# Eight-core decoder trunk: squares and sums ahead of weight halvings, no adaLN dots in D, Sqrt's table ahead, ones multiplied in gaps

## The chip, the cores and the metric

One Trainium2 chip, all 8 NeuronCores. The cores exchange nothing: each computes its own 64 of the 512 output rows, with the halo rows that they need. The time is the device time of the slowest core in microseconds, from one launch of the program.

## What is computed

A decoder trunk of two layers, in float32. Cut to what matters here:

```python
for l in range(DEPTH):
    mod = (silu(c) @ ada_w[l] + ada_b[l])              # adaLN: six vectors of 1024
    sh1, sc1, g1, sh2, sc2, g2 = jnp.split(mod, 6, axis=-1)
    h = rms_norm(x, norm1_w[l]) * (1 + sc1) + sh1
    q, k, v, z, gates = jnp.split(h @ w_in[l], [...], axis=-1)
    y_attn = sliding_window_attention(rope(q), rope(k), v, sinks)
    y_sgu = spatial_gating(gelu(z), ...)
    gate_a, gate_b = jnp.split(sigmoid(gates), 2, axis=-1)
    x = x + g1 * ((gate_a * (y_sgu @ proj_a[l]) + gate_b * (y_attn @ proj_b[l])) @ w_out[l])
    h2 = rms_norm(x, norm2_w[l]) * (1 + sc2) + sh2
    x = x + g2 * conv_ffn(h2, ...)                     # gate, causal conv, silu, * up, down
return rms_norm(x, final_norm_w)
```

## The kernel before, in words

Activations lie transposed: 128 partitions of features by columns of sequence positions. With its halo a core has 324 columns at the start of layer 0, 196 in layer 0's mixers, 194 and 66 in layer 1, and 64 at the end.

**Weights** come as 134 blocks of 1 MB (0.75 MB for the last third of a D product), in the order in which they are used. Each is a block of 256 output columns. The order of the work is a list of users, one for each block or norm: RMS, NORM, KV, ZV x4, U x4, Q x4, then MIX and GA in turn x4, GB x4, PA x4, PB x4, O x4, RMS, NORM, G and UP in turn x11, D x4 (three blocks each), and so for each layer, with one norm more at the end. Every engine walks this list in the function of its own block, so an engine's order is the order of the code. SyncE issues all large loads in one queue: a block may be loaded when the block that held its slot before is done (`w_done`). There are 5 slots at first, and more of them when other tiles are no longer used.

**Halved weights.** In KV, ZV, G, UP and D of layer 0 and KV, ZV of layer 1, a float32 weight is split in two float32r parts, high and low. ScalarE writes the high part (`hi`, L793, an ACTIVATE Copy at L802), three blocks ahead of TensorE; VectorE writes the low part (`lo`, L970, a subtraction at L976), two blocks ahead. All others (`plain`, L648, and `by_rows`, L668) multiply in float32.

**adaLN.** The product of silu(c) with 12 groups of 1024 x 1024 weights is made by VectorE: 80 tiles of 128 x 1024 (512 KB each) come through a ring of 6 buffers, and each is a multiply and sum, a "dot" (`ada_dot`, L982, recorded at L986). `ADA_DOTS` and `ADA_DOTS_DOWN` say how many dots are put behind each block's `lo`. A tile's load stands in SyncE's queue ahead of a weight block, and waits until the dot of six tiles before is done (L534).

**A norm.** O and D add their product to X (L1190, VectorE). ScalarE squares the two new tiles of X (`squares`, L804, recorded at L808), VectorE adds the squares of the first six tiles (`add_square`, L989, called from `late`, L1224), and the user RMS has TensorE multiply them with a tile of ones: the sum (L712) and the last two tiles of squares (L714, L715). ScalarE takes the root (L833; Sqrt is in another table than the functions before it), VectorE the reciprocal (L1101), then VectorE and ScalarE scale, shift and split tile by tile (L1009, L1042, L1050, L844, L847), and TensorE begins the next product with the first tile. The norm ahead of G in layer 0 is called norm 1 below, that ahead of KV in layer 1 norm 2, that ahead of G in layer 1 norm 3, and the last one norm 4.

**Order around the change.** ScalarE's loop at L930 and VectorE's at L1294 do, for each user `u`: the results of the user before (`consume(last)`), the halvings ahead, and what is put off (`late`). On ScalarE, after O or D the first `hi` comes ahead of the squares:

```python
soon = last is not None and (last.kind in ("RMS", "NORM") or last.kind == "G" and last.l == 0)
```

On VectorE, `lo(ahead[0])` comes ahead of `late(last)`, so ahead of the squares' additions. At D3 of layer 0, VectorE halves D3's last block and the first two of layer 1 (KV and ZV0) ahead of its last update of X.

**Attention** is spread over the users from Q2 to PA3: in each, VectorE masks one unit's scores (L1246 to L1253), makes the dots, and normalises the unit before (L1259, L1262), which TensorE transposes (L597) some 2 us after the next user has begun. PB's results are multiplied and added into M by VectorE (L1172, L1175), and O reads M: its first block needs the last of M's eight tiles for its last two steps.

Of the kernel before, what the change touches and what calls it, by code (L numbers as in the profile page):

```python
# [55 lines left out]
def rows_of(n):  # L56
# [40 lines left out]
RING, SPLIT, ADA_RING = 5, 4, 6  # L97
HI_AHEAD, LO_AHEAD = 3, 2
UNITS = [DT * len(q) for q in Q_ROWS]

HALVED = (("KV", "ZV", "G", "UP", "D"), ("KV", "ZV"))
ADA_DOTS = {"ZV": (2, 3, 3, 3), "U": (1,) * 4, "Q": (1,) * 4, "GA": (3,) * 4, "GB": (3,) * 4, "PA": (3, 2, 3, 2),
            "PB": (1, 2, 1, 2), "O": (1,) * 4, "UP": (0, 1) * 5 + (0,)}
ADA_DOTS_DOWN = (2, 1, 1)

# [9 lines left out]
def schedule():  # L117
# [5 lines left out]
    def add(kind, l, i, parts=0, kts=(DT,)):  # L123
        mine = []
        for n in range(parts):
            mine.append(len(blocks))
            blocks.append((l, kind, i * parts + n if parts > 1 else i, kts[n % len(kts)]))
            dots = 0
            if l == 0 and kind == "D" and i < 3:
                dots = ADA_DOTS_DOWN[n]  # L130
            elif l == 0 and kind in ADA_DOTS:
                dots = ADA_DOTS[kind][i]
            for _ in range(dots):
                tiles.append(len(blocks) - 1 + LO_AHEAD)
        users.append(User(kind, l, i, mine))
        if parts:
            add_sums(l)
# [111 lines left out]
def trunk_kernel(nc, x, positions, consts, cols, cond, weights, ada0, ada, sinks, ln, mixw, mixb, out):  # L249
# [136 lines left out]
    WSC = at("WSC", [P, DT], F32)  # L386
    EPSC = at("EPSC", [P, 1], F32)
    MX = at("MX", [P, 2, 2], F32)
    NMX = at("NMX", [P, 2, 2], F32)
# [30 lines left out]
    with ExitStack() as ctx:  # L420
# [130 lines left out]
        def _(pe):  # L551
# [116 lines left out]
            def by_rows(u, src, c0, ready, before):  # L668
# [3 lines left out]
                for b in u.blocks:  # L672
# [11 lines left out]
                    done += kt  # L684

            def never(k):
                pass
# [4 lines left out]
            for u in users:  # L692
# [10 lines left out]
                if u.kind == "RMS":  # L703
                    n = COLS_X - norm_start(i)
                    if i == 0:

                        for k in range(DT - 2):
                            pe.wait_ge(sq_ready, k + 1)
                            mm(PS[:, 2 * s, 0:n], ONES[:], SQ[:, k % 2, 0:n], start=k == 0, stop=False).then_inc(sq_added, 1)
                    else:  # L710
                        pe.wait_ge(sq_added, (DT - 2) * (i + 1))
                        mm(PS[:, 2 * s, 0:n], ONES[:], ACC[:, 0:n], start=True, stop=False)  # L712
                    pe.wait_ge(sq_ready, DT * (i + 1))
                    mm(PS[:, 2 * s, 0:n], ONES[:], SQ[:, 0, 0:n], start=False, stop=False)  # L714
                    mm(PS[:, 2 * s, 0:n], ONES[:], SQ[:, 1, 0:n], start=False, stop=True).then_inc(aux_done, 1)  # L715
                elif u.kind == "KV":
                    b = u.blocks[0]
# [72 lines left out]
        def _(act):  # L790
# [36 lines left out]
            def consume(u):  # L827
# [37 lines left out]
                elif u.kind in ("O", "D"):  # L865
                    wait_freed(act, u)
                    for k in (2 * i, 2 * i + 1):
                        squares(2 * l + (1 if u.kind == "O" else 2), k)
                elif u.kind == "G":
                    wait_result(act, u)  # L870
# [64 lines left out]
            for u in users + [None]:  # L935
# [4 lines left out]
                ahead = parts_ahead(u, HI_AHEAD)  # L940
                soon = last is not None and (last.kind in ("RMS", "NORM") or last.kind == "G" and last.l == 0)
                if soon and last is not users[0]:
# [22 lines left out]
        def _(dve):  # L965
# [317 lines left out]
            for n, j in enumerate(first_dots):  # L1283
                if n == ADA_FIRST * DT - 4:
                    consume(users[0])
                if n == ADA_FIRST * DT - 2:
# [5 lines left out]
                                       accum_out=ADA_SUM[:, j:j + 1]).then_inc(ada0_sum, 1)  # L1292
            last, older = None, None
            for u in users + [None]:  # L1294
# [10 lines left out]
                for w in steps[:1]:  # L1305
                    if w < UNITS[u.l]:
                        mask_and_max(u.l, w)
                for b in ahead[:1]:
                    lo(b)
                for x in (older, last):  # L1310
                    if x is not None and put_off(x) == (x is older):
                        late(x)
# [159 lines left out]
```

## Time and profile before

| what | before |
|---|---|
| runs (us) | 681.65, 683.42, 683.86; median 683.42 |
| the profiled execution (us) | 682.96 |
| its span, slowest core (core 5) | 681.1 |
| spans of the eight cores | 671.6 to 681.1 |
| granted clock of the cores, mean | 0.946 to 0.958 |
| busy: TensorE, VectorE, ScalarE | 85%, 60%, 34% |
| read from HBM | 196.18 MB, 288 GB/s over the span |
| chain that ended last | PE 77%, DMA 7%, issue 7%, DVE 4%, SPq 3%, ACT 2% |

The page is of core 5, and its times count from the start of its span; 1.9 us of the execution's time lie outside the span. TensorE's busy share says little alone: ask in which stretches it waits, and for whom. The clock of TensorE is granted at 1.0 or 0.5 of its full speed.

### The profile page before, as it was taken

To read this page: it belongs to the slowest core of one execution; us is meant where nothing else is said; L and a number is where in the kernel's file an instruction comes from. 1 tells how busy PE (TensorE), PEld (TensorE's weight loads), DVE (VectorE), ACT (ScalarE), POOL (GpSimd) and SP (SyncE) were. 2 spreads that over 40 slices of the span, in tenths; PEclk is the share of its full clock that TensorE was granted. 3 is DMA by queue.
4 is the path that set the end of the run, shared out by engine and by line. 5 is a ranking of instruction groups with operands and counts; after the bars stand their busy time and mean duration, and the time that the engine had idled before them with its cause. 6 is when DMAs were issued, how large, how long until landed. Compare 5 with 4: busy or idle time off the path is not lost.

```text
span 681.1 us, 14604 instructions; the slowest of 8 cores (671.6 to 681.1 us)
## 1 busy us (share of the span) xinstructions
PE 579.1 (85%) x6220; PEld 548.9 (81%) x6220; DVE 411.5 (60%) x907; ACT 230.0 (34%) x481; POOL 14.8 (2%) x30
## 2 busy tenths in 40 slices
PE   0419999999999999599999989959978867598695
PEld 0219999988889999499999989949966667587695
DVE  2788747788768554889888699876254301322112
ACT  1437121134322001476766363364223300132211
POOL 0000001021000000000000100000001000000000
PEclk9959999999999999789999989978999988898989
DMA  7999999987899999447777999999599999889940
GB/s 239 323 333 311 339 290 344 321 269 252 257 329 344 342 321 338 164 163 270 258 242 239 283 346 343 313 346 350 191 324 334 336 356 323 321 267 331 343 176 16
DMA packets 36096, 197.38 MB, mean 290 GB/s; under 512 B 5056, under 2 KB 5440, under 8 KB 19520
## 3 DMA queue, kind: packets, MB, share of 16 engines
q1 hardware_dynamic: 35600, 195.89, 86.1%
q8 instruction: 49, 0.80, 0.5%
q10 hardware_dynamic: 432, 0.56, 0.4%
q14 instruction: 15, 0.12, 0.1%
HBM read 196.18 MB, written 0.26 MB: 288 GB/s over the span
## 4 chain that ended last, share of the span: by engine, by line
PE 77%; DMA 7%; issue 7%; DVE 4%; SPq 3%; ACT 2%; ACTq 0%; DVEq 0%
PE PS L660 33%; PE PS L640 14%; DMA WS<-weights 7%; PE PS L641 6%; PE PS L678 6%; SPq L515 3%; PE PS L744 3%; PE PS L745 3%; PE PS L746 3%; PE PS L586 3%; PE PS L613 2%; PE PS L757 2%; PE PS L597 1%; DVE WL L976 1%; PE PS L731 1%
## 5 line engine op out<-in xcount | busy, mean ns | idle before, releaser
L660 PE MATMUL PS<-HF,WS 128*64 128x66 f32 (+1 forms) x2240 | 152.5, 253 | 17.5 <-issue 15.4
L660 PEld LDWEIGHTS PS<-HF,WS 128*64 128x64 f32 (+1 forms) x2240 | 143.7, 154 | 28.5 <-issue 26.5
L802 ACT ACTIVATE WH<-WS 128x2048 fp32r<-128x2048 f32 (+1 forms) x44 | 82.2, 1873 | 92.4 <-DMA WS<-weights 92.3
L986 DVE CUSTOM_DVE_ANT_0 ADA<-ADA,COND 128x1024 f32<-128x1024 f32 x80 | 95.7, 1222 | 27.9 <-DMA ADA<-ada 27.4
L640 PE MATMUL PS<-H,WH 128*128 128x392 f32 x352 | 104.9, 369 | 4.2 <-DVE H L1050 4.2
L976 DVE TENSOR_TENSOR WL<-WS,WH 128x2048 fp32r<-128x2048 f32 (+1 forms) x44 | 98.1, 2234 | 0.1
L641 PE MATMUL PS<-H,WL 128*128 128x196 f32 x352 | 90.0, 256 | 0.0
L640 PEld LDWEIGHTS PS<-H,WH 128*128 128x128 f32 x352 | 67.6, 192 | 4.6 <-issue 4.6
L641 PEld LDWEIGHTS PS<-H,WL 128*128 128x128 f32 x352 | 68.8, 195 | 0.0
L640 PE MATMUL PS<-FF,WH 128*128 128x388 f32 x176 | 52.6, 370 | 2.8 <-issue 2.8
L895 ACT ACTIVATE SM<-SM,NMX 128x257 f32<-128x257 f32 (+2 forms) x48 | 22.4, 468 | 90.0 <-DVE NMX L1253 90.0
L1204 DVE SCALAR_TENSOR_TENSOR CV<-PS,COL,CV 128x194 f32<-128x194 f32 (+1 forms) x88 | 24.9, 345 | 34.0 <-ACT CV L874 34.0
L744 PE MATMUL PS<-WH,H 128*128 128x256 f32 (+2 forms) x160 | 45.0, 282 | 0.0
L641 PE MATMUL PS<-FF,WL 128*128 128x194 f32 x176 | 44.9, 255 | 0.0
L745 PE MATMUL PS<-WL,H 128*128 128x256 f32 (+2 forms) x160 | 44.9, 280 | 0.0
L746 PE MATMUL PS<-WH,H 128*128 128x256 f32 (+2 forms) x160 | 44.8, 280 | 0.0
L640 PEld LDWEIGHTS PS<-FF,WH 128*128 128x128 f32 x176 | 33.9, 193 | 3.2 <-issue 3.0
L660 PE MATMUL PS<-YA,WS 128*64 128x66 f32 (+1 forms) x384 | 31.2, 273 | 4.2 <-issue 4.2
L641 PEld LDWEIGHTS PS<-FF,WL 128*128 128x128 f32 x176 | 34.6, 196 | 0.0
L660 PEld LDWEIGHTS PS<-YA,WS 128*64 128x64 f32 (+1 forms) x384 | 30.7, 170 | 4.5 <-issue 4.5
L660 PE MATMUL PS<-YS,WS 128*64 128x66 f32 (+1 forms) x384 | 31.8, 266 | 2.9 <-issue 2.9
L660 PE MATMUL PS<-M,WS 128*64 128x66 f32 (+1 forms) x384 | 29.6, 258 | 4.4 <-issue 4.4
(131 smaller groups left out, 793.3 us busy)
## 6 DMA issues: line engine op xcount, KB each, us to landing
WS<-weights SPq DMA_DIRECT2D x126, 1024.0 KB, 11.9
ADA<-ada SPq DMA_DIRECT2D x96, 512.0 KB, 12.9
WS<-weights SPq DMA_DIRECT2D x8, 768.0 KB, 13.7
LN<-ln SPq DMA_DIRECT2D x2, 1024.0 KB, 15.5
X<-x SPq DMA_DIRECT2D x1, 1296.0 KB, 16.2
MIXW<-mixw SPq DMA_DIRECT2D x2, 512.0 KB, 14.8
MIXB<-mixb SPq DMA_DIRECT2D x1, 784.0 KB, 12.2
CST<-consts SPq DMA_DIRECT2D x1, 768.0 KB, 29.5
```

The costliest lines, as they stand in the source:

```text
L640: mm(dst, WH[:, w, k, wc], x2, start=done + k == 0, stop=False)
L641: ins = mm(dst[:, 0, :], WL[w_slot[b]][:, k, wc], x2[:, 0, :], start=False, stop=last)
L660: ins = mm(PS[p0:p0 + width, 2 * u.slot + j, 0:n], WS[w_slot[b]][:, k, c:c + width], src[:, done + k, c0:c0 + n], start=done + k == 0, sto ...
L678: ins = mm(PS[h * OWN:(h + 1) * OWN, 2 * u.slot, 0:P], src[:, done + k, c0:c0 + OWN], WS[w_slot[b]][:, k, h * P:(h + 1) * P], start=done + ...
L744: mm(dst, xh, WH[:, w, k, :], start=k == 0, stop=False)
L745: mm(dst, xh, WL[w_slot[b]][:, k, :], start=False, stop=False)
L746: ins = mm(dst, xl, WH[:, w, k, :], start=False, stop=k == DT - 1)
L802: A(WH[:, piece(b), 0:kt], WS[w_slot[b]][:, 0:kt], ACT.Copy).then_inc(w_hi, 1)
L895: ins = A(c, c, ACT.Exp, bias=NMX[0:q, n % 2, h:h + 1], accum_out=DEN[0:q, n % 2, h:h + 1])
L976: v.tensor_tensor(WL[w_slot[b]][:, 0:kt], WS[w_slot[b]][:, 0:kt], WH[:, piece(b), 0:kt], ALU.subtract).then_inc(w_lo, 1)
L986: v.tensor_tensor_reduce(tile, tile, COND[:], 1.0, 0.0, ALU.mult, ALU.add, accum_out=ADA_SUM[:, n:n + 1]).then_inc(ada_sum, 1)
L1204: ins = v.scalar_tensor_tensor(c, result(u)[:, a, tap:tap + NO[l]], w, c, ALU.mult, ALU.add)
```

## The change

Five things. `squares` of O and D are made by ScalarE ahead of `hi` of the same step, and VectorE adds them (`late`) ahead of `lo`. At D3 of layer 0 VectorE puts off the halvings of KV and ZV0 until after NORM. The dots move: D has none, O and UP together have 8 where they had 9, PB, PA, GB, GA and ZV have more. ScalarE takes the root of a constant after the squares of O1 and D1, which loads Sqrt's table there. TensorE multiplies ones with ones, 6 times ahead of a norm's sum and 14 times behind it (not behind norm 4's).

```diff
+IDLE_SUM, IDLE_NORM = 6, 14
...
-ADA_DOTS = {"ZV": (2, 3, 3, 3), "U": (1,) * 4, "Q": (1,) * 4, "GA": (3,) * 4, "GB": (3,) * 4, "PA": (3, 2, 3, 2),
-            "PB": (1, 2, 1, 2), "O": (1,) * 4, "UP": (0, 1) * 5 + (0,)}
-ADA_DOTS_DOWN = (2, 1, 1)
+ADA_DOTS = {"ZV": (3, 4, 3, 4), "U": (1,) * 4, "Q": (1,) * 4, "GA": (4,) * 4, "GB": (4, 3, 4, 3), "PA": (3, 3, 3, 3),
+            "PB": (2,) * 4, "O": (1, 1, 0, 0), "UP": (0, 1) * 5 + (1,)}
...
+    ROOT = at("ROOT", [P, 1], F32)
...
+            def idle_work(u, count):
+
+                for _ in range(count):
+                    mm(PS[:, 2 * u.slot + 1, 0:P], ONES[:], ONES[:], start=True, stop=True)
...
+                        idle_work(u, IDLE_SUM)
                         pe.wait_ge(sq_added, (DT - 2) * (i + 1))
                         mm(PS[:, 2 * s, 0:n], ONES[:], ACC[:, 0:n], start=True, stop=False)
                     pe.wait_ge(sq_ready, DT * (i + 1))
                     mm(PS[:, 2 * s, 0:n], ONES[:], SQ[:, 0, 0:n], start=False, stop=False)
                     mm(PS[:, 2 * s, 0:n], ONES[:], SQ[:, 1, 0:n], start=False, stop=True).then_inc(aux_done, 1)
+                    if 0 < i < 2 * DEPTH:
+                        idle_work(u, IDLE_NORM)
...
                     for k in (2 * i, 2 * i + 1):
                         squares(2 * l + (1 if u.kind == "O" else 2), k)
+                    if i == 1:
+                        A(ROOT[:], EPSC[:, 0:1], ACT.Sqrt)
...
-                soon = last is not None and (last.kind in ("RMS", "NORM") or last.kind == "G" and last.l == 0)
+                soon = last is not None and (last.kind in ("RMS", "NORM", "O", "D") or last.kind == "G" and last.l == 0)
...
+                summed = last is not None and last.kind in ("O", "D")
+                if summed:
+                    late(last)
+                if u is not None and u.kind == "D" and u.i == DT // 2 - 1 and u.l < DEPTH - 1:
+                    later = [b for b in ahead if blocks[b][0] != u.l]
+                    ahead = [b for b in ahead if blocks[b][0] == u.l]
+                if last is not None and last.kind == "NORM":
+                    for b in later:
+                        lo(b)
+                    later = []
                 for b in ahead[:1]:
                     lo(b)
                 for x in (older, last):
-                    if x is not None and put_off(x) == (x is older):
+                    if x is not None and put_off(x) == (x is older) and not (x is last and summed):
                         late(x)
```

**Place one: VectorE at the end of layer 0.** X<-PS is the update of X by D2 and D3, WL_100 the low part of D3's last block, WL_95 and WL_96 those of KV and ZV0; H_52 is layer 1's input. Before:

```order
L1190 SCALAR_TENSOR_TENSOR X<-PS,MOD,X 128x194 x4
L976 TENSOR_TENSOR WL_100<-WS_85,WH 128x1536
L998 TENSOR_TENSOR ACC<-ACC,SQ 128x194 x2
L976 TENSOR_TENSOR WL_95<-WS_80,WH 128x2048
L976 TENSOR_TENSOR WL_96<-WS_81,WH 128x2048
L1190 SCALAR_TENSOR_TENSOR X<-PS,MOD,X 128x194 x4
L1090 TENSOR_TENSOR MOD<-ADA_SUM,COL 128x8
L1017 SCALAR_TENSOR_TENSOR WSC<-MOD,COL 128x8
L1101 RECIPROCAL RMS<-RMS 128x194
```

Now (line numbers of the changed kernel are 9 higher here; the slots are others, D3's last block is in WL_97, and KV's and ZV0's low parts are WL_98 and WL_99):

```order
L1199 SCALAR_TENSOR_TENSOR X<-PS,MOD,X 128x194 x4
L1007 TENSOR_TENSOR ACC<-ACC,SQ 128x194 x2
L985 TENSOR_TENSOR WL_97<-WS_82,WH 128x1536
L1199 SCALAR_TENSOR_TENSOR X<-PS,MOD,X 128x194 x4
L1026 SCALAR_TENSOR_TENSOR WSC<-MOD,COL 128x8
L1110 RECIPROCAL RMS<-RMS 128x194
```

and behind the norm:

```order
L1061 SCALAR_TENSOR_TENSOR H_52<-NT,MOD,H_52 128x194 x3
L985 TENSOR_TENSOR WL_98<-WS_83,WH 128x2048
L985 TENSOR_TENSOR WL_99<-WS_84,WH 128x2048
L985 TENSOR_TENSOR WL_100<-WS_85,WH 128x2048
L1084 STREAM_SHUFFLE TMP<-PS 128x194
```

Two halvings have left the place ahead of D3's update of X, and stand behind the last tile of the norm.

**Place two: SyncE's queue in layer 0,** from the load of PB1's weights (the first WS row) to that of O2's (the last). Before:

```order
L540 DMA WS_81<-weights 128x2048
L535 DMA ADA<-ada 128x1024 x2
L540 DMA WS_82<-weights 128x2048
L535 DMA ADA<-ada 128x1024
L540 DMA WS_83<-weights 128x2048
L535 DMA ADA<-ada 128x1024 x2
L540 DMA WS_84<-weights 128x2048
L535 DMA ADA<-ada 128x1024
L540 DMA WS_80<-weights 128x2048
L535 DMA ADA<-ada 128x1024 x2
L540 DMA WS_81<-weights 128x2048
```

Now:

```order
L539 DMA WS_81<-weights 128x2048
L534 DMA ADA<-ada 128x1024 x3
L539 DMA WS_82<-weights 128x2048
L534 DMA ADA<-ada 128x1024 x2
L539 DMA WS_83<-weights 128x2048
L534 DMA ADA<-ada 128x1024 x2
L539 DMA WS_84<-weights 128x2048
L534 DMA ADA<-ada 128x1024 x2
L539 DMA WS_80<-weights 128x2048
L534 DMA ADA<-ada 128x1024 x2
L539 DMA WS_81<-weights 128x2048
```

Between the same blocks stand 11 tiles where 8 stood. Counted over the whole queue, 13 tiles more than before stand ahead of the block of O2, and of that of G0 (the tiles of PB's last dots come just ahead of O2's block), 11 more ahead of G1's, and 0 more ahead of layer 1's first.

**Place three: TensorE at norm 1.** Before:

```order
L660 MATMUL PS<-M_60,WS_82 128x196 x16
L712 MATMUL PS<-ACC,ONES 128x196
L714 MATMUL PS<-SQ,ONES 128x196
L715 MATMUL PS<-SQ,ONES 128x196
L640 MATMUL PS<-H_51,WH 128x392
```

Now:

```order
L659 MATMUL PS<-M_60,WS_82 128x196 x16
L688 MATMUL PS<-ONES 128x128 x6
L717 MATMUL PS<-ACC,ONES 128x196
L719 MATMUL PS<-SQ,ONES 128x196
L720 MATMUL PS<-SQ,ONES 128x196
L688 MATMUL PS<-ONES 128x128 x14
L639 MATMUL PS<-H_51,WH 128x392
```

Twenty matmuls of 128 columns stand around the three of the sum.

## Rows read from the trace of the kernel before

**Rows 1.** Stretches: us, busy of five engines, clock, DMA share, GB/s.

```profile
80.00:100.00 20.00, 20.00 (x155) 20.00 (x154) 8.78 (x23) 3.62 (x9) 0.00 (x0) 1.00 1.00 298
124.00:147.00 23.00, 23.00 (x146) 20.28 (x145) 18.74 (x62) 6.07 (x24) 2.30 (x4) 1.00 0.95 317
147.00:181.00 34.00, 34.00 (x241) 29.60 (x240) 27.30 (x83) 12.50 (x51) 4.58 (x8) 1.00 0.79 237
181.00:204.00 23.00, 23.00 (x149) 20.79 (x148) 16.58 (x52) 6.30 (x25) 0.00 (x0) 1.00 0.96 312
204.00:234.00 30.00, 30.00 (x209) 28.23 (x208) 20.76 (x50) 5.35 (x22) 0.00 (x0) 1.00 1.01 343
...
477.00:489.00 12.00, 12.00 (x106) 11.81 (x106) 1.50 (x4) 1.31 (x5) 0.00 (x0) 1.00 0.55 189
489.00:580.00 91.00, 69.88 (x1772) 62.39 (x1772) 30.37 (x125) 19.97 (x76) 2.68 (x6) 0.96 0.97 327
```

**Rows 2.** Timeline around norm 1: start us, us, engine, line, what, idle before.

```profile
257.68 19.23 PE L660 MATMUL PS<-M,WS 128*128 128x196 f32 x115
...
276.98 1.91 ACT L802 ACTIVATE WH<-WS 128x2048 fp32r<-128x2048 f32 x1 [2.63 <-DMA WS<-weights]
...
279.92 0.74 DVE L1190 SCALAR_TENSOR_TENSOR X<-PS,MOD,X 128x196 f32<-128x196 f32 x2
...
281.38 1.02 PE L714 MATMUL PS<-SQ,ONES 128*128 128x196 f32 x2 [0.23 <-ACT SQ L808]
...
287.20 0.66 PE L640 MATMUL PS<-H,WH 128*128 128x392 f32 x1 [4.15 <-DVE H L1050]
```

**Rows 3.** TensorE's groups in 287:292.5, then in 293:300: count, busy, mean ns.

```profile
L640 PE MATMUL PS<-H,WH 128*128 128x392 f32 x10 | 5.5, 588 | 4.2 <-DVE H L1050 4.2
...
L640 PE MATMUL PS<-H,WH 128*128 128x392 f32 x25 | 7.5, 370 | 0.0
```

**Rows 4.** Timeline around norm 2.

```profile
445.93 4.49 DVE L976 TENSOR_TENSOR WL<-WS,WH 128x2048 fp32r<-128x2048 f32 x2
...
447.53 0.25 PE L641 MATMUL PS<-FF,WL 128*128 128x194 f32 x1
...
450.33 1.39 DVE L1190 SCALAR_TENSOR_TENSOR X<-PS,MOD,X 128x194 f32<-128x194 f32 x4
...
461.52 2.28 DVE L976 TENSOR_TENSOR WL<-WS,WH 128x2048 fp32r<-128x2048 f32 x1
...
465.95 0.30 PE L744 MATMUL PS<-WH,H 128*128 128x256 f32 x1
```

**Rows 5.** Timeline at the end of PB and the start of O.

```profile
254.98 1.22 DVE L986 CUSTOM_DVE_ANT_0 ADA<-ADA,COND 128x1024 f32<-128x1024 f32 x1 [0.56 <-DMA ADA<-ada]
...
256.72 0.57 DVE L1175 TENSOR_TENSOR M<-GA,GB 128x392 f32<-128x392 f32 x1
...
255.52 6.80 PE L660 MATMUL PS<-M,WS 128*128 128x196 f32 x40
```

**Rows 6.** Timeline in GA0: VectorE's normalising, then TensorE's transposes that need it.

```profile
149.45 0.15 DVE L1259 RECIPROCAL RDEN<-DEN 68x2 f32<-68x2 f32 x1
...
150.95 0.41 PE L597 MATMUL PS<-CST,SM 68*128 68x68 f32 x4
```

**Rows 7.** A wait of TensorE at D's start, and the stretch around it.

```profile
395.06 0.42 PE L640 MATMUL PS<-FF,WH 128*128 128x388 f32 x1 [2.83 <-issue]
...
380.00:400.00 20.00, 17.17 (x108) 16.97 (x107) 13.25 (x20) 9.43 (x13) 1.98 (x2) 0.91 0.98 321
```

**Rows 8.** Timeline around norm 3.

```profile
587.79 1.16 PE L660 MATMUL PS<-M,WS 128*64 128x66 f32 x33
...
593.07 3.79 PE L660 MATMUL PS<-HF,WS 128*64 128x66 f32 x64 [2.02 <-DVE HF L1042]
```

**Rows 9.** Timeline around norm 4.

```profile
674.80 1.28 ACT L833 ACT_TABLE_LOAD   x1
...
675.10 0.39 PE L715 MATMUL PS<-SQ,ONES 128*128 128x64 f32 x2
```

More of the change, by code:

```diff
@@ L128, in add @@
             dots = 0
-            if l == 0 and kind == "D" and i < 3:
-                dots = ADA_DOTS_DOWN[n]
-            elif l == 0 and kind in ADA_DOTS:
+            if l == 0 and kind in ADA_DOTS:
                 dots = ADA_DOTS[kind][i]
@@ L1292, in _ @@
                                        accum_out=ADA_SUM[:, j:j + 1]).then_inc(ada0_sum, 1)
-            last, older = None, None
+            last, older, later = None, None, []
             for u in users + [None]:
```

## The prediction

> **What bounds the kernel now.** I read the stretches first, since an average over this kernel says little. In layer 0 TensorE is busy in every microsecond of the stretches shown between 80 and 234 us, at full clock, while DMA moves 237 to 343 GB/s; where it reads 343 its share is 1.0, so I take that for full speed [rows 1]. From 489 to 580 TensorE is busy 69.88 of 91 us and DMA has a share of 0.97: there the weights bound. Just ahead, from 477 to 489, DMA has a share of 0.55 and TensorE none idle: the weights' slots are full, and loads wait for TensorE. So whatever is won or lost ahead of 477 shifts the transfers behind it, and reaches the end.
>
> Then the timeline around each norm, where TensorE stands still. At norm 1 the last O matmul starts its run at 257.68 and ends 19.23 us later, at 276.91; X's last update starts at 279.92, the squares' product at 281.38, the next layer's first matmul at 287.20 [rows 2]. At norm 2 D's last matmul ends at 447.78, and X's update starts at 450.33, behind two halvings of 4.49 [rows 4]. After both gaps TensorE runs slow: the same matmul takes 588 ns, later 370 [rows 3].
>
> Last, who waits for the dots. PB's last dot starts at 254.98 when its tile lands, M's last add ends at 257.29, and O's first block, started at 255.52, needs it for its seventh of eight steps: at 255.5 + 12 matmuls of 0.334 = 259.5 [rows 5]. The 0.334 is 19.23 / 115 records, two records a matmul [rows 2]. The margin is 2.2 us.
>
> **The change part by part,** against the profiled execution, 682.96 us (its span 681.1, 1.9 outside it); it lies 0.46 below the median of the runs, within their spread of 2.2. A difference under 0.3% (2.05 us) can't be told from none.
>
> *Dots moved ahead: +4.8.* By the last dot of PB 13 more tiles of 0.524 MB have to be in, at 343 GB/s 1.53 us each: 19.9 us of transfer, in stretches in which TensorE never waits. Room for them is where DMA is not full. Counted by its share: 23 x 0.05 + 34 x 0.21 + 23 x 0.04 = 9.2 us [rows 1]. The last tile is then 19.9 - 9.2 = 10.7 us later, and O waits 10.7 - 2.2 = 8.5. Counted by bytes against 343: 20 x 45 + 23 x 26 + 34 x 106 + 23 x 31 GB/s, together 5.8 MB or 16.9 us; the tile comes 3.0 later, and O waits 0.8. The lower end is set by something else: in GA0, GA1 and GA2 a fourth dot (1.15 us from start to start) stands ahead of the normalising. That starts at 149.45 and takes some 0.75, and the transposes start at 150.95 [rows 6]: 0.75 of room, so 0.4 lost three times, 1.2. Between 1.2 and 8.5 I take the middle, 4.8, since neither way of counting the room is nearer to this stretch. All of it falls on TensorE ahead of norm 1, mostly in O's first block. Behind the waiting dots VectorE's queue holds the normalising, M and the updates of X, and SyncE's queue the next weights. In GB two users have a fourth dot ahead of the normalising too: between 0 and a whole dot (1.2) each; I take 0, since what they lose comes off the wait in O. ZV's three dots more delay nothing that TensorE takes next, 0.
>
> Here a rule of the Trainium skill can be weighed. By "DMA: Bandwidth & Descriptors", section Bandwidth, a core gets about 358 GB/s when both cores of an HBM domain stream. This trace's full stretch has 343. By the page's figure, an estimate, the 13 tiles would need 19.0 instead of 19.9 us and the sum would be 0.9 lower. I keep the row.
>
> *Clock after that wait: +0.9.* A wait of 2.83 us was followed by slow matmuls; in its 20 us the mean clock is 0.91, so 1.8 us were lost [rows 7]. The wait here may be one of that size or several short ones: between 0 and 3.6 (two such), I take half of one.
>
> *Squares and sums first, norm 1: -2.8.* O's last block now ends without a dot or a halving ahead of X's update. From X's start to the product took 281.38 - 279.92 = 1.46, so the product comes some 1.65 after O's end instead of 4.47. ScalarE still has `hi` of G1 ahead of the last squares; its weights landed at 276.98 when O ended at 276.91 [rows 2]. They come later now (11 more tiles), O's end too, and by the 5.7 of the first two terms. Between 0 and -2.8; I take the whole.
>
> *Norm 2: -2.4.* X's update starts at 447.9 instead of 450.33 [rows 4]. The two halvings that it overtakes now come behind the norm: the first starts at 461.52, where one stood already, two of 2.28 end at 466.1, and ZV0 started at 465.95. So +0.15, and the clock can win nothing in KV. D itself has 12 dots less on VectorE and DMA; TensorE was not waiting there, so nothing.
>
> *Ones in the gaps.* A matmul of 128 columns costs 0.334 x 128 / 196 = 0.22 by the rate of [rows 2]: 6 are 1.3, within the 1.65 to 2.2 until the squares are there; 14 are 3.1, within the 4.15 between the sum and the first tile [rows 2]; with some 0.5 less at norm 2 they still fit. With no gap left above 1.3 us I expect full clock: the two products of squares, 0.67 each at half clock, save 0.7 at norm 1 and 0.7 at norm 2. In G0, ten of 16 pairs of matmuls ran slow, 5.5 us for what takes 3.0 [rows 3]; but the tiles come one by one from VectorE and ScalarE, so between 0 and -2.5 I take -1.0.
>
> *Norm 3: -1.1.* The columns are few: O's end to the first G matmul was 593.07 - 588.95. Now 6 ones, the sums and 14 ones end at about 593.7, 0.6 late, but G0's 64 records then run at full speed, 1.9 instead of 3.79 us [rows 8]. G0 ends at 595.6 at best instead of 596.86, and VectorE's tiles may hold it: between +0.6 and -1.3, I take -1.1.
>
> *Norm 4: -0.4.* The sum ended at 675.49 and the table at 676.08 [rows 9]. The table is gone, 0.6; the 6 ones delay the sum by 0.2. At norms 1 and 2 the table ends inside the slow products, and is part of their terms.
>
> **Sum:** 4.8 + 0.9 - 2.8 - 2.4 + 0.15 - 0.7 - 0.7 - 1.0 - 1.1 - 0.4 = -3.25. 682.96 - 3.25 = **679.7 us**.
>
> **Rivals.**
>
> *The extra tiles find room.* The 16.9 us counted by bytes speak for it, since a queue with more in it works without pauses. Only the 1.2 of GA are lost: -9.1 + 0.15 + 1.2 = -7.75, 675.2 us. Against it: VectorE waits for tiles all through PA and PB already.
>
> *They find the least room.* Terms of 8.5 for the wait, 2.7 for the clock (one and a half times the loss of [rows 7]), and -8.95 for the other terms give +2.25, 685.2 us, between no change and slower. For it: 204 to 234 has a share of 1.01, and later stretches take three tiles more.
>
> *The ones find half the clock (slower than before).* They pay only where the clock is full when they start. If O's wait for its last tiles falls close ahead of norm 1, or the small waits of layer 1's O ahead of norm 3, the ones take 0.44 each: 6 and 14 take 2.6 and 6.1. Then the first matmul behind norm 1 comes 10.6 after O's end instead of 10.3 [rows 2], norm 2 is alike, norm 3's G0 ends 4.4 late (4.3 more for the ones than at full clock), norm 4 is 1.0 late: 5.7 + 0.3 + 0.3 + 4.4 + 1.0 = +11.7, 695 us. The point is whether more than some 2 us of idle lie ahead of the ones. In the trace TensorE is busy to the last matmul of O and D at norms 1 and 2, which speaks against it.
>
> *Layer 1 swallows it.* If the transfers bound from norm 2 on without a pause, norm 2's -3.0 never reaches the end: 682.7 us. The share of 0.55 from 477 to 489 speaks against it.
>
> **How the numbers follow.** The forecast has 0.45 (of it 0.37 below 681.4), room for the tiles 0.22, least room 0.20 (half on either side of 685.5), ones at half clock 0.07, swallowed 0.06. Faster by over 0.3%: 0.37 + 0.22 = 0.59. Within: 0.08 + 0.10 + 0.06 = 0.24. Slower: 0.10 + 0.07 = 0.17. The forecast's own range is 677 to 682.5; to hold the time 8 times in 10 the range takes in the first rival below and the second above: 674 to 686.5. The ones at half clock stay outside.
>
> **What would show it.** Right: TensorE idle for 2 to 6 us in O's first block, with VectorE's dots of PB starting as their tiles land; a product of squares within 2 us of O's and D's last matmul; clock 1.0 through norms 1, 2 and 3; ZV0 some 15 us after D's last matmul instead of 18.2; from 489 on the same stretch as before, 3 us earlier. Wrong: O's first block without a wait (then 675), the clock at 0.5 within the ones, a halving of ScalarE that ends behind O's last update of X, or waits of TensorE for transposes in GB, which I costed at nothing.

## The result, and the profile after

The changed kernel takes **710.19 us** (median of ten runs, 708.27 to 712.74) against 683.07 for the kernel before in the same session: ratio **1.041, 95% interval 1.038 to 1.044**. The forecast was 679.7, with a range up to 686.5. The profiled execution took 707.53, 24.6 more than that of before. Medians here are of all executions of a kernel; ratios leave out, by one rule for both kernels, executions in which one die was slowed further, so they can lie some thousandths off the quotient of two medians.

The first view is the spans and clocks of the cores. Half of them have a mean clock near 0.92:

```profile
core 3: 686.9 us, clock 0.963
core 4: 703.7 us, clock 0.918
core 5: 702.0 us, clock 0.923
...
die 0 (median of its cores): 685.0 us, clock 0.964
die 1 (median of its cores): 702.8 us, clock 0.923
```

So there are two losses. Cores at full clock are some 9 us later than before; the others lose 17 more. This is no disturbance of one execution: in all 14 executions that list their cores at least one pair of cores (0 and 1, 2 and 3, 4 and 5, 6 and 7) is at 0.935 or below, 34 pairs of 56. In the profiled execution of before no core was below 0.946.

The stretches of core 5 (columns as in [rows 1]) show when, and below them one stretch of core 1, which stays at full clock:

```profile
60.00:200.00 140.00, 139.16 (x964) 129.61 (x963) 109.49 (x273) 37.17 (x119) 11.13 (x16) 1.00 0.95 315
270.00:280.00 10.00, 9.75 (x41) 9.75 (x42) 3.95 (x9) 0.62 (x2) 0.00 (x0) 0.68 1.02 344
280.00:290.00 10.00, 10.00 (x52) 10.00 (x51) 6.65 (x11) 8.13 (x9) 0.00 (x0) 0.81 0.70 205
300.00:400.00 100.00, 99.94 (x593) 98.74 (x594) 81.08 (x116) 60.50 (x79) 0.00 (x0) 0.81 0.70 209
400.00:440.00 40.00, 40.00 (x243) 40.00 (x242) 30.22 (x37) 21.57 (x24) 2.58 (x2) 0.81 0.99 303
445.00:470.00 25.00, 25.00 (x176) 25.00 (x175) 12.16 (x16) 12.67 (x13) 0.00 (x0) 1.00 0.92 283
```

```profile
300.00:400.00 100.00, 99.48 (x680) 98.51 (x680) 87.14 (x123) 64.18 (x83) 1.33 (x2) 1.00 0.74 238
```

The clock is at 1.00 up to O's wait but for 3.4 us at half from 221 on, falls to half in O's wait, comes back at 276, and from 279 to 443 it is granted at **0.81, a value between the two levels** (1.2 and 2.4 GHz) that the trace of before does not show at all. TensorE is busy throughout, and the FFN's matmuls cost more, though less than the 1.23 of the clock: in 300 to 400 there are 593 records where core 1 has 680, and G and UP take 118.9 us instead of 106.1, 1.12 times as long (table below).

The second loss is O's. The timeline of TensorE in core 1, with its two waits for M inside O's first block; beside it [rows 5] of before had none:

```profile
261.67 2.82 PE L659 MATMUL PS<-M,WS 128*128 128x196 f32 x16
267.01 2.39 PE L659 MATMUL PS<-M,WS 128*128 128x196 f32 x8 [2.53 <-DVE M L1184]
272.46 20.18 PE L659 MATMUL PS<-M,WS 128*128 128x196 f32 x104 [3.06 <-DVE M L1184]
292.48 1.50 PE L688 MATMUL PS<-ONES 128*128 128x128 f32 x12
293.81 0.50 PE L717 MATMUL PS<-ACC,ONES 128*128 128x196 f32 x2
...
294.90 3.29 PE L688 MATMUL PS<-ONES 128*128 128x128 f32 x28
299.22 0.42 PE L639 MATMUL PS<-H,WH 128*128 128x392 f32 x1 [1.03 <-DVE H L1059]
```

And in the chain of core 1 (start us, us, what), from 188 to 270 the only transfers waited for are tiles of adaLN:

```profile
188.75 13.31 DMA ADA<-ada
...
203.35 14.46 DMA ADA<-ada
...
220.35 14.09 DMA ADA<-ada
...
235.72 16.95 DMA ADA<-ada
...
253.96 16.12 DMA ADA<-ada
```

Before O, TensorE's transposes (PS L596) wait for VectorE's normalising, as the waits of core 6 up to 276 say (who, for whom, us in total, times, longest); before has none of them there:

```profile
PE PS L596 <- DVE SM L1271: 4.5, 6, 1.6
PE PS L659 <- DVE M L1184: 3.6, 1, 3.6
```

For all that follows, the marks below are read from TensorE's timeline of each core: O's first matmul, O's end, the first matmul of G, of D, D's end, the first of layer 1, O's end there, the last matmul. They are means over the cores named, so the last differs from the time of the slowest core. The kernels below the changed one are explained in the next section.

```
                                O start | O    norm1 G,UP   D    norm2 to O's end  rest | last
before (8 cores)                  254.4 | 21.4 10.2  106.7  52.9  9.5  131.5       84.5 | 671.1
changed, 4 cores at full clock    260.4 | 30.4  6.7  106.1  51.5  6.6  132.5       86.2 | 680.5
changed, 4 cores with 0.81        261.5 | 30.9  7.0  118.9  54.2  6.6  132.4       86.5 | 697.9
no ones, 4 cores at full clock    261.4 | 29.3  6.8  106.3  52.1  6.6  130.8       83.4 | 676.8
old dots (8)                      254.6 | 21.4  8.1  106.3  53.4  7.3  134.3       86.6 | 671.9
order alone (8)                   253.9 | 21.4  8.7  107.0  53.5  7.1  132.7       84.5 | 668.7
order again, other chip (8)       254.8 | 21.4 10.6  107.2  54.5  7.5  134.3       85.1 | 675.4
dots alone, 4 cores at full clock 259.9 | 29.6  8.3  105.8  52.8  7.0  131.4       84.7 | 679.6
stall O, nothing of the change    253.9 | 30.1  6.9  107.2  53.1  9.6  132.3       86.8 | 679.9
```

### The profile page after: what moved, and what is told of

Read it like the earlier page. It is cut to its first block, busy times and chain, and to the rows that moved or that the text cites. A ratio compares the mean times of both kernels' runs of the same rounds, so it can differ in the third digit from the quotient of the medians.

```text
span 705.7 us, 14868 instructions; the slowest of 8 cores (683.0 to 705.7 us)
## 1 busy us (share of the span) xinstructions
PE 612.7 (87%) x6352; PEld 580.0 (82%) x6352; DVE 413.2 (59%) x907; ACT 230.6 (33%) x485; POOL 15.6 (2%) x30
## 4 chain that ended last, share of the span: by engine, by line
PE 69%; DMA 13%; DVE 7%; issue 6%; SPq 4%; ACT 1%; DVEq 0%; ACTq 0%
PE PS L659 23%; PE PS L639 17%; DMA ADA<-ada 10%; PE PS L640 7%; PE PS L677 6%; SPq L514 3%; DVE ADA L995 3%; PE PS L751 3%; DMA WS<-weights 3%; PE PS L752 3%; PE PS L753 3%; PE PS L585 2%; PE PS L688 1%; PE PS L596 1%; PE PS L612 1%
## 5 line engine op out<-in xcount | busy, mean ns | idle before, releaser
L639 PE MATMUL PS<-H,WH 128*128 128x392 f32 x352 | 118.2, 404 | 0.5 <-DVE H L1059 0.4
L640 PE MATMUL PS<-H,WL 128*128 128x196 f32 x352 | 95.4, 271 | 0.0
L640 PEld LDWEIGHTS PS<-H,WL 128*128 128x128 f32 x352 | 78.5, 223 | 0.0
L639 PEld LDWEIGHTS PS<-H,WH 128*128 128x128 f32 x352 | 76.0, 216 | 1.9 <-DVE H L1059 1.3
L659 PE MATMUL PS<-M,WS 128*64 128x66 f32 (+1 forms) x384 | 35.3, 286 | 10.8 <-DVE M L1184 6.6
L659 PEld LDWEIGHTS PS<-M,WS 128*64 128x64 f32 (+1 forms) x384 | 34.2, 178 | 11.6 <-DVE M L1184 7.2
L815 ACT ACTIVATE SQ<-X 128x324 f32<-128x324 f32 (+4 forms) x40 | 11.9, 337 | 96.0 <-DVE X L1199 89.5
L1199 DVE SCALAR_TENSOR_TENSOR X<-PS,MOD,X 128x194 f32<-128x194 f32 (+3 forms) x40 | 12.4, 360 | 44.3 <-PE PS L570 16.1
```

What stands on the lines that cost most here:

```text
L639: mm(dst, WH[:, w, k, wc], x2, start=done + k == 0, stop=False)
L640: ins = mm(dst[:, 0, :], WL[w_slot[b]][:, k, wc], x2[:, 0, :], start=False, stop=last)
L659: ins = mm(PS[p0:p0 + width, 2 * u.slot + j, 0:n], WS[w_slot[b]][:, k, c:c + width], src[:, done + k, c0:c0 + n], start=done + k == 0, sto ...
```

## The experiments

**Which part does it.** Theory S: O's wait for late tiles, and the clock's return in O, bring the 0.81. Theory W: the ones do. Each kernel differs from the changed one, or from before, as its diff says.

```diff
# old dots: ADA_DOTS, ADA_DOTS_DOWN and their use as before, the rest changed
# dots alone: the kernel before with the changed ADA_DOTS, none in D
# no ones
-IDLE_SUM, IDLE_NORM = 6, 14
+IDLE_SUM, IDLE_NORM = 0, 0
# order alone: both of "old dots" and "no ones"
```

> The changed kernel with the dots where they were before (tables ADA_DOTS and ADA_DOTS_DOWN of the kernel before); order, table load and ones stay. Theory S (stall): late adaLN tiles make O wait, all cores of a die come back from half clock within O in a few us, and the granted clock of that die then is 0.81 for 160 us. Then here O waits for nothing, no core shows 0.81, and the gains at the norms (8.9 by the prediction's terms) are kept: some 674 us, 0.987 of before. Theory W (ones): the twenty ones close the rest that TensorE had between O and the FFN, and that brings the 0.81. Then one die shows 0.81 again and the time is some 674 + 16 = 690 us.

> The kernel before with the new tables of dots and nothing else of the change. S: O waits for some 8 to 10 us in its first blocks, clock 0.5 there, then 0.81 on a die for 160 us: 683 + 8 (what the undisturbed die of the changed kernel lies above before) + 9 (the gains that are not here) + 16 = 716 us. W: the same wait but no 0.81: some 700 us.

> The changed kernel with both counts of ones at 0. S: O's wait and the 0.81 stay, the products of squares run slow again: 710 + 2 to 5 = 712 to 715 us. W: the 0.81 is gone: 710 - 16 + 2 to 5 = 696 to 699 us.

> Old dots, no ones: of the change only squares and sums ahead of halvings, KV's and ZV0's halvings behind the norm, and Sqrt's table ahead. Both theories: no 0.81. By the prediction's terms -2.8 at norm 1, -2.4 and +0.15 at norm 2, -0.6 at norm 4: some 677.5 us, 0.992 of before. If the ones are worth what the prediction gave them (0.7 + 0.7 + 1.0 + 1.1 less 0.2), it lies 3.3 us above the kernel with old dots and ones.

Measured, with 682.89 for before: old dots **681.95 (0.9986, 0.9963 to 1.0010)**; dots alone **707.16 (1.036, 1.032 to 1.040)**; no ones **706.76**; order alone **679.69 (0.9964, 0.9948 to 0.9980)**. None of the 24 executions with old dots lists a pair below 0.94; all ten of dots alone and no ones have a pair at 0.92 or less. S holds and W falls. The times were off: old dots is 8 us above its expectation, order alone 2, dots alone 9 below. The sign of the ones was off too: without them the changed kernel takes not 2 to 5 us more but 3 less (two sessions), and with old dots they do not save 3.3 us but cost 2.3 (the two intervals overlap).

**Clock or dots.** Is it the fall to half clock within O, or the moved dots?

```diff
# fill O: changed kernel, no other ones
+                    if l == 0 and i == 0:
+                        idle_work(u, 28)
                     plain(u, M[l], ...
# stall O: kernel before, VectorE ahead of the last add into M
+                        for r in range(18 if l == 0 and i == DT // 2 - 1 else 0):
+                            ...
+                            v.tensor_tensor(PAD[:], COND[:, 0:256], COND[:, 256:512], ALU.add).then_inc(padded, 1)
```

> The changed kernel with its other ones at 0, and 28 ones ahead of O's first product in layer 0 (6.2 us at 0.22 each, where O waited 5.6 us in two waits). Theory S1: what brings the 0.81 is the fall to half clock within O and the return of the cores of a pair in the middle of O's products. Then O's late start costs the same, but the clock stays at 1.0 and no core shows 0.81: the undisturbed cores of the changed kernel without ones, some 684 + 2, less 2 for the clock: 684 us. Theory S2: the moved dots bring it whatever the clock does in O (their transfers or VectorE's load): 0.81 again and 707 us.

> The kernel before, no dot moved; 18 additions of 128x256 in a chain stand on VectorE ahead of the last add into M of layer 0 (they compute nothing that is used), some 6 to 9 us, so that O waits 4 to 7 us with its products begun. S1: clock 0.5 within O, its return there, then 0.81 on one pair of cores or more in nearly every run: 683 + 6 + 2 + 16 = 707 us. S2: no 0.81, 683 + 8 = 691 us.

Fill O: **697.72 (1.015, 1.008 to 1.021)**; stall O: **694.05 (1.009, 1.005 to 1.012)**; before 686.83 on this chip. The stretches of dots alone (core 2), fill O (core 6) and stall O (core 6):

```profile
270.00:280.00 10.00, 8.69 (x43) 8.69 (x44) 4.36 (x10) 0.00 (x0) 0.00 (x0) 0.83 0.99 360
280.00:290.00 10.00, 10.00 (x54) 10.00 (x53) 5.94 (x11) 7.25 (x9) 0.00 (x0) 0.85 0.79 299
300.00:400.00 100.00, 100.00 (x590) 100.00 (x589) 80.23 (x113) 61.53 (x78) 0.00 (x0) 0.80 0.60 208
```

```profile
270.00:280.00 10.00, 10.00 (x66) 10.00 (x65) 6.03 (x12) 0.62 (x2) 0.00 (x0) 1.00 0.99 342
300.00:400.00 100.00, 99.88 (x674) 99.91 (x675) 87.10 (x123) 64.69 (x84) 0.91 (x2) 0.98 0.71 234
```

```profile
260.00:270.00 10.00, 6.56 (x29) 6.56 (x30) 6.99 (x18) 2.53 (x3) 0.00 (x0) 0.66 0.70 240
270.00:280.00 10.00, 10.00 (x62) 10.00 (x61) 7.34 (x10) 4.62 (x6) 0.00 (x0) 1.00 0.59 200
300.00:400.00 100.00, 98.64 (x681) 98.38 (x679) 84.76 (x112) 65.75 (x84) 3.67 (x2) 1.00 0.80 265
```

With the same tiles late and ones in place of the wait, the clock stays at 1.00 in O, and no core of the profiled execution shows 0.81 in layer 0. That speaks against S2, but no kernel with the moved dots and without the fill ran on this chip, so that the fill avoided the 0.81 is not shown by itself. The time missed as well: S1 gave 684, it is 13.7 above. And the fall alone was not enough here: stall O falls and returns, and stays at 1.00. Neither S1 nor S2 is shown. Both kernels show 0.81 late in layer 1, from 651 (fill O) and 574 (stall O) on, in two pairs each; fill O's time holds some of that.

**Transfers at the return, and the chip.** S3: the return must meet transfers at full rate, which stall O did not have (share 0.59 against 0.99). Stall PB delays ScalarE's last write of YA instead:

```diff
+                for r in range(20 if n == UNITS[0] - 1 else 0):
+                    ...
+                    A(PAD[:], COND[:, 0:256], ACT.Copy).then_inc(padded, 1)
                 A(YA[l][:, t, qb * P:qb * P + q], PS[:, O_BANK, 0:q], ACT.Copy).then_inc(ya_ready, 1)
```

> The kernel before with the new tables of dots again, as the measure for this chip: O stalled on one chip with the clock at 0.5 and 0.81 after it, while on another chip a stall made without moved dots was followed by no 0.81 in layer 0. Theory C (chip): the second chip does not show 0.81 behind O at all; if this is such a chip, this run has 683 + 17 = 700 us. Otherwise 707 us, and pairs of cores at 0.81 from about 280 to 441.

> The kernel before, no dot moved; 20 copies of 128x256 in a chain stand on ScalarE ahead of its last write of YA in layer 0 (they compute nothing that is used), 8 to 10 us, so that PB waits 4 to 8 us at its start, in a stretch where the DMA share is 1.0. VectorE's dots and the transfers go on. Theory S3: 0.81 comes when TensorE returns from half clock while the transfers run at their full rate (share 0.99 to 1.03 at the return in the two runs that had it, 0.71 and then 0.56 where the stall was made on VectorE). Then pairs of cores show 0.81 within 10 us of the return, for about 160 us: 683 + 7 + 2 + 16 = 708 us. Rival S4: it needs what only the moved dots make (two waits within O's first block, O 6 us later): no 0.81 in layer 0, 690 to 693 us.

> The run with additions on VectorE ahead of the last add into M again, beside the next one on the same chip: O waits 5.9 us, and at the return from half clock the DMA share is 0.7, then 0.56. S3: no 0.81 before 300 us in any core: 690 to 694 us. Rival (chip): the first such run was on a chip that does not show it; here pairs of cores go to 0.81 behind O and some executions take 700 to 707.

> The run with copies on ScalarE ahead of the last write of YA again: PB waits at its start, where DMA has a share of 1.0. S3: in half of the executions or more a pair of cores has a mean clock of 0.92 or less, and these take 698 to 707 us; the others 687. Rival (chip): none here, 687 us in all.

First session (before 684.85): dots alone again 709.52, six of six executions with the 0.81; stall PB 702.77, three of four at 699.7 or more. Its core 2, TensorE's return and the stretches:

```profile
240.26 21.93 PE L662 MATMUL PS<-YA,WS 128*128 128x196 f32 x106 [5.67 <-issue]
```

```profile
240.00:250.00 10.00, 9.74 (x47) 9.77 (x48) 2.45 (x5) 0.16 (x2) 0.00 (x0) 0.78 0.70 205
250.00:260.00 10.00, 10.00 (x51) 10.00 (x50) 3.23 (x6) 0.00 (x0) 0.00 (x0) 0.81 0.92 312
```

One stall with no dot moved, and the 0.81 is there, 4 us after the return. So the 0.81 needs no moved dot. That the stall brought it is less sure: beside it, four of the 17 executions of the kernel before also took 704 us or more with a pair at 0.911 or below. And in a second session (before 690.54) stall O is at 695.67 (1.005) and stall PB at 695.51 (1.005): neither has the 0.81 in layer 0 in its profiled execution, and only one of stall PB's ten and two of stall O's reached 699. S3's difference did not repeat. **What decides between stall and stall stays open.** One pattern in the profiled executions, seen and not tested: in the changed kernel, dots alone (twice), no ones, and six and seven tiles (below), ten of the twelve pairs whose two cores return in O within 4 us of each other go to 0.81, and one more pair after an earlier return; of the eleven pairs further apart two do. The stalls do not follow it: in their four profiled executions twelve pairs return within 4 us of each other behind the stall, and one goes to 0.81. Nor does before at norm 1, where all four pairs return within 4 us and none goes.

**Why the tiles were late.** I had counted room by the DMA's idle share. Four kernels, all with the order part and no ones, move fewer tiles ahead of O2's block:

```diff
# one tile:    GB 3,3,3,3 -> 4,3,3,3; O 1,1,1,1 -> 1,1,1,0
# six tiles:   ZV +1, GB0 +1, PA +2, PB +2; D 12 -> 6
# seven tiles: ZV +3, PA +2, PB +2, none in GA, GB; UP 5 -> 7; D 12 -> 3
# ZV three:    ZV +3; D 12 -> 9
```

> The order and table parts of the change, no ones, and 6 tiles more ahead of O2 instead of 13 (half of D's dots stay). The 13 made O's end 14.8 us late; with the 2.2 of margin that is 17.0 us of lateness for 19.9 us of transfer, so there was room for 2.9. Six are 9.2 of transfer: 9.2 - 2.9 - 2.2 = 4.1 us late at O's end. S: if a wait in O or PA of that size lets the clock fall, 0.81 in some pairs: 679.7 + 4 + 16 = 700 us. If it does not fall: 679.7 + 4 - 1 (half the gain in D) = 683 us.

> The order and table parts, no ones, and the old dots but for one: GB0 has four instead of three, O3 none. Theory Q (queue): a tile's load waits in SyncE's queue for the dot six tiles before; with three dots in each user of GA and GB those waits end in step, a fourth one makes the queue, weights behind it included, wait for the next user's dots (in the run with six tiles that tile was issued 8.3 us after the one before it, and the weight block behind it 11.6 us later than in the run with the order alone). Then PA's and PB's tiles are some 10 us late though one tile alone moved: O ends at 285 instead of 275, clock 0.5 at O and 0.81 in some pairs: 700 to 705 us. Rival T (transfer): one tile is 1.5 us, within the margin of 2.2: 679.7 us, 0.996 of before.

> As the run before this one, but seven tiles more ahead of O2: three in ZV, two in PA, two in PB; three in each user of GA and GB as before; D keeps three dots, UP has seven. Q: the queue is not held in GA and GB, what ZV's three delay is made up in the pause from 147 to 181 (DMA share 0.79), and PA's and PB's four are 6.1 us of transfer less 2.2 of margin: O ends 4 us later than with the order alone (279 instead of 275), and less late than with six tiles (289) or one (285). T: seven tiles are worse than six and than one: O's end at 290.

> The order and table parts, no ones, and three tiles more in ZV alone (D keeps 9 dots); GA, GB, PA, PB and O have their old dots. In the run with seven tiles the weights of GA and GB were issued 5 to 7 us late and that did not shrink in the pause from 147 to 181. Theory P (the delay is kept): the queue runs in step with the users there, so the three tiles' delay of 4 to 6 us is still there at PB: O ends 2 to 4 us later than with the order alone, 277 to 279. Rival M (made up): the pause takes it, O ends at 275 and the time is 0.996 of before.

How much later than in the order alone a block lands, and when it is issued, is the mean over eight cores of the DMA rows of SyncE; runs of the later sessions start some 1 us late throughout:

```
              issue of GB3's block   landing: GB3's, PA3's, O2's   O's end
one tile              +9.4                    7.2    6.0     6.6    278.9
six tiles            +10.6                    8.9    6.4    13.3    289.3
seven tiles           +4.2                    3.8    5.0    12.0    286.2
ZV three              +2.8                    2.3    3.2     4.4    278.1
changed (13)         +11.1                   10.6    9.2    15.9    291.6
```

(O's end with the order alone is 275.3; 276.2 in the session of ZV three.) The timeline of SyncE's queue shows the hold: first the order alone, then six tiles, core 6. A row is the span over which its loads were issued:

```profile
166.47 2.62 SPq L537 DMA_DIRECT2D ADA<-ada  x3
169.13 0.43 SPq L542 DMA_DIRECT2D WS<-weights  x1
177.08 2.62 SPq L537 DMA_DIRECT2D ADA<-ada  x3
```

```profile
169.76 10.94 SPq L537 DMA_DIRECT2D ADA<-ada  x4
180.74 0.43 SPq L542 DMA_DIRECT2D WS<-weights  x1
```

Three loads take 2.62; the fourth stands 8 us for a dot that VectorE makes only with the next user, and the weights stand behind it. So Q's mechanism is there with a single tile: 8 us of hold, and GB3's block lands 6 late (7.2 less the 1.2 of its session) for a transfer of 1.5. It falls short in the sum, since some is made up: one tile ends O 3.6 later, not 10, and at 693.11 is 1.001 of before (0.997 to 1.004). Three of its ten executions took 704.6 to 706.4 with a pair at 0.918 or less, as Q expected of some, where of the 31 of before one took over 695; the trace is not of such an execution. Seven tiles without that hold: 693.97, 1.0035 (1.0002 to 1.0068), O 11 later, not 4; the four tiles in PA and PB, where the share is 1.0, cost 8 (12.0 - 3.8), two each. Six tiles: 704.56, three of four executions with the 0.81. ZV's three lie between P and M: against the order alone of their session GA3's block lands 5.0 late, GB3's 1.9, O2's 2.0, and O ends 1.9 later; 688.23, 0.9967 (0.9939 to 0.9995). So the DMA's idle share between 147 and 181 makes up 3 of 5 us that come late into it, but it is no room for a tile placed there, which makes its own hold.

**The other parts.**

```diff
# dots in UP: order, no ones; ADA_DOTS old but for "UP": (2, 1) * 5 + (2,), none in D
# ones 12: order, old dots; ones only if i in (1, 2)     # ones 34: only if i > 2
```

> Squares and sums ahead, Sqrt's table ahead, no ones; D has no dots, and its 12 stand in UP of layer 0 (17 there), so none moves ahead of O. S1 and S2: O does not wait, no 0.81. D was 2 us shorter in the changed kernel's undisturbed cores than in the run with old dots (51.5 against 53.5 from its first to its last matmul). If UP has room for 12 dots of 1.2 us: 679.7 - 2 = 677.5 us. If VectorE has none there (it is busy 85% of 300 to 400), the halvings come late and it is up to 5 us slower than the run with old dots: 684 us.

> As the run with only the order (679.7 us), with ones at norms 1 and 2 and none at the other norms. In the run with all ones the stretch from O's end in layer 1 to the end was 2.1 us longer, and norm 1 was 0.6 shorter. Theory: the ones of norm 3 and of the last norm cost, those of norms 1 and 2 do not: 679 us. Rival: those of norms 1 and 2 bring the waits of layer 1 (134.3 instead of 132.7 from its first matmul to O's end): 681 us.

> The order and table parts, old dots, ones only at norms 3 and 4 (layer 1's second norm and the last one). Against the run with the order alone (0.9964 of before) the run with all ones (0.9986) was 2.1 us longer from O's end in layer 1 on. Theory: these ones cost it: 0.999 of before. Rival: the ones of norms 1 and 2 cost it, by shifting layer 1: 0.9964.

> The order and table parts alone once more, for a second measurement of what gained. Theory: 0.9964 of before again, between 0.9948 and 0.998. Rival: the first ratio was that chip's, and here it is 1.000.

Dots in UP: **1.0015 (0.9983 to 1.0047)**; G and UP take 113.5 instead of 107.0, D 52.4 instead of 53.5: VectorE has no room there. Ones 12: **0.9959 (0.9926 to 0.9993)**; ones 34: **0.9972 (0.9954 to 0.9991)**. Neither pair of norms is told from the order alone, and neither theory is shown; ones 34 has a rest of 85.5 against 84.5. The order alone again, on another chip: **0.9975 (0.9948 to 1.0001)**. It beats the changed kernel everywhere; against before, the first session shows 0.36% and the second fits it without showing it alone.

## Why the prediction was wrong, by its own steps

**Dots moved ahead, +4.8 with 0.9 for the clock: the first step that failed.** On cores at full clock O starts 6.0 later and takes 9.0 longer, 15.0 together, where the bounds allowed 8.5 for the wait and 2.7 for the clock. "Room for them is where DMA is not full" was the error, in both ways of counting it. SyncE's queue waits for the dot six tiles before, and a fourth tile in one user of GB made everything behind it wait for the next user. In the changed kernel the hold is there from GA on: the block of GA3 is issued 0.2 later than in the order alone, that of GB0 10.9 later. I had looked at what a fourth dot does to TensorE in GA, and put it at three times 0.4 (the transposes there waited 0.27 to 0.28 each), not at what a fourth tile does to the queue. Of the 4.5 us that the transposes waited in core 6, 0.8 lie in GA. None lie in GB, which I had costed at nothing and named as a sign of being wrong; 3.7 lie in PA, at 211 to 228, where I had not looked. One sum was off besides: a transfer of 19.0 instead of 19.9 us lowers the upper bound by 0.9, and so the middle by 0.4, not by 0.9.

**The clock.** The step took a wait to cost half clock for a while. It did, but then the FFN ran at 0.81: 12.8 in G and UP and 2.7 in D (118.9 - 106.1, 54.2 - 51.5), 17.4 at the last matmul. No rival had a third value of the clock. By the Trainium skill, "TensorE: Matmul & The Clock Gate", section Seeing it yourself, a current limit takes a whole die to 13/16 within 5 to 20 us of a third core starting dense matmuls, for as long as the load lasts. The 0.81 of the rows agrees in value, and it began 3 to 10 us after a return. The rest differs, and the measurement decides: before, four cores of each die were busy at 1.00 from 80 to 234 and through 300 to 390; pairs of one die went alone (34 of 56, never one core of a pair in the changed kernel); and at 443 it ended in core 5 with TensorE busy.

**Norm 1, -2.8 and -0.7: the size came out, 10.2 to 6.7, but not by these causes.** The same 6.8 stands without ones, so the 0.7 is not theirs, though they did keep the clock up: at norm 1 it falls to half in one of eight cores with them and in all eight without. And the 2.8 is not the order's alone: with the old dots O's update of X still stood behind a dot, in the order alone (core 1, O's end 275.84):

```profile
276.64 1.22 DVE L998 CUSTOM_DVE_ANT_0 ADA<-ADA,COND 128x1024 f32<-128x1024 f32 x1
...
277.78 0.75 DVE L1202 SCALAR_TENSOR_TENSOR X<-PS,MOD,X 128x196 f32<-128x196 f32 x2
...
279.23 0.78 PE L722 MATMUL PS<-SQ,ONES 128*128 128x196 f32 x2 [3.06 <-ACT SQ L818]
```

The order again has 10.6. One tile has no dot in O3 and still 10.5: there X's update stood behind a halving. And both stalls, the kernel before with nothing of the change, have 6.9 in each of their two sessions (stall O, core 6, O's end 282.66):

```profile
282.69 0.75 DVE L1196 SCALAR_TENSOR_TENSOR X<-PS,MOD,X 128x196 f32<-128x196 f32 x2 [0.47 <-PE PS L662]
...
289.53 0.67 PE L642 MATMUL PS<-H,WH 128*128 128x392 f32 x1 [4.44 <-DVE H L1052]
```

In the stalls and in the changed kernel TensorE has fallen behind VectorE, and X's update starts 0.04 us after O's last matmul, in 39 of 40 cores; in before it starts 1.9 to 5.2 after. So norm 1 gives back some 3 us of a stall ahead of it, with or without the new order, and that the term fitted is luck.

**Norm 2, -2.4, -0.7, +0.15:** 9.5 to 6.6, as summed, but again without ones as well. Order alone has 7.1 and dots alone 7.0, against 9.6 in stall O: either the halvings put off or the dots gone from D bring 2.4 or 2.5, and both together 2.9, which the sum had given to the halvings and the ones. **G0, -1.0:** 106.7 to 106.1 with ones, 106.3 without, so at most 0.6. **D without dots, 0:** it was worth up to 1.4 (52.9 to 51.5; in dots alone 52.8).

**Norms 3 and 4, -1.1 and -0.4: wrong in sign.** The rest is 86.2 with ones and 83.4 without, on cores at full clock of the changed dots, and 86.6 against 84.5 with the old. In core 1 of the changed kernel:

```profile
594.20 1.60 PE L688 MATMUL PS<-ONES 128*128 128x128 f32 x12
...
597.68 0.44 PE L717 MATMUL PS<-ACC,ONES 128*128 128x66 f32 x2 [1.88 <-issue]
...
598.40 4.97 PE L688 MATMUL PS<-ONES 128*128 128x128 f32 x28
...
603.30 2.09 PE L659 MATMUL PS<-HF,WS 128*64 128x66 f32 x64
```

The 64 records behind the norm run in 2.09 as forecast, but they start 9.0 us after O's end here, and 6.1 in core 0, instead of 4.1 [rows 8]. Two things are in it: a wait that the profile gives no cause for (0.2 to 2.7 in six of eight cores of the changed kernel and 0.8 to 2.7 in five of old dots, none in the eight of ones 34), and ones partly at half clock, 4.97 here and 4.79 in core 6 against 3.34 in the other six. That is "the ones find half the clock", at this norm alone, and for some 2 to 3 us instead of 4.4. Why some cores are at half clock there was not tried.

**Layer 1 swallows it:** the stretch to O's end there is 131.5 before, 132.5 in the changed kernel and 132.7 in the order alone. Of the 3.9 that the order alone gains at the two norms (1.5 and 2.4), 2.4 is left at the last matmul; so part of this rival came true. The 1.5 is of one session: order again has 10.6 and 7.5, with no trace of before beside it.

Norms 1 and 2 came out in size, norm 1 by luck; what the forecast lacked was a price for a late tile that goes beyond its transfer, and any thought for what a new stall does to the clock afterwards.

## What to carry to other kernels

Before loads are moved ahead in an in-order queue, list for each what it waits for and when that is done; an idle share of the DMA in a stretch is no room if the queue stands there for something else. A new stall of a few us in a dense stretch on all cores can cost much more than its length, so look at the granted clock of every core, and at pairs, not at the page of one. It can also cost less: a gap behind the stalled stage shrinks when the other engines have caught up, as norm 1 did, so a shorter gap is not yet the gain of the change made there. Filling a gap with matmuls kept the clock up in O, and no 0.81 followed there (not tried against the unfilled kernel on the same chip); at norms 1 and 2 it kept the clock up and gained nothing, since the gap was short already.

## What the runs showed of the hardware

The granted clock has a third value, 0.81, that comes to both cores of a pair within 0.2 us of each other. In layer 0 it lasts some 160 us (159.8 and 163.7 in the changed kernel's two pairs), and ends while TensorE is busy; a fall to half clock at norm 1 inside it does not end it (no ones, dots alone). It also comes late in layer 1, from 569 us or later, to one or two pairs of fill O, both stalls, one tile and ones 12, and holds there, with falls to half clock inside, to 665 us or later; it begins 7 to 23 us after the pair's last return. Ones 12 has the old dots and no stall, so neither is needed for it. How readily it comes seems to depend on the chip or the session: the kernel before was at 683.1, 682.9, 686.8, 684.9, 690.5 and 690.6 us in six sessions, and in the fifth most of its executions list a pair near 0.92. Times are therefore compared with before within a session; the marks of the table are compared across sessions, and hold a doubt of some 1 us (O starts 0.9 later in order again than in order alone).
